# A projection's short unit put last, one ring of eight send slots for two streams, and a new split of the DMA issues between ScalarE and SyncE

## The chip, the cores and the metric

The kernel runs as one program on the 8 cores of one Trainium2 chip. Each core has TensorE (PE in the profile), VectorE (DVE), ScalarE (ACT), GpSimd (POOL) and SyncE (SP); 16 DMA engines move its data. A DMA is begun by an instruction in the order of SP or of ACT. The metric is the device time of the slowest core, in microseconds. A time of this kernel can be told from another when they differ by about 0.5%, some 7 us.

## What is computed

One layer of a hybrid block over 2048 latent and 128 context tokens of width 1024. The parts that matter here:

```python
xn = rms_norm(x, p['g_norm1']) * (1 + scale1) + shift1
proj = xn @ p['w_in']                       # 2560 channels: x_r, y_r (512 each), hy_in (1536)
xc = dwconv1d(x_r, ...)                     # 4 taps
h_f = rglru(xc, h0_f, ..., False)           # gates, then a scan over all tokens, per direction
h_b = rglru(xc, h0_b, ..., True)
o_r = (h_f + h_b) * gelu(y_r)
hy = dwconv1d(hy_in, ...)                   # 3 taps
v, x1, x2 = split(hy)
k_f = hyena_filter_fft(...)                 # filters: hidden @ w3, times decay, then FFT
z = x1 * fft_long_conv(v, k_f[:, 0], bias0)
z = x2 * fft_long_conv(z, k_f[:, 1], bias1)
o = concat(rms_norm(o_r), rms_norm(z)) @ w_out
x = x + gate1 * o                           # then a gated ConvFFN with w_up and w_down, and a last norm
```

## The kernel before

Three parts run one after the other on every core. `in_proj` (the first 520 us) normalizes all tokens and projects a core's channels; `hyena` (to about 1105 us) makes the long convolutions; `tail` does the output product and the FFN on the core's own window of tokens. Every engine has its own list of instructions in the order of the code; they meet at semaphores (`wait_ge`, `then_inc`). What orders the work around the change is this code order, in `hyena` an order that is written out by hand as strings.

**Projection.** 20 units (`UNITS`), each 128 channels, in four groups `ct` 0 to 3 of five: "x" (input of the recurrence), "y", "o" (the second gate `x2`, needed only in the core's window) and two "h" (`v` and `x1`). A unit is a product of 128 channels with five blocks of tokens (`TILE_BLOCKS`: 512, 512, 512, 384, 256 columns), 24 matmuls each (8 parts of the depth, high and low halves of the values, L987). "y" has one block, "o" block 0 and two lone columns beside the window (`beside_window`, L999). Blocks 1 to 4 read `xh_rest`, `xl_rest`, block 0 `xh_first`, `xl_first`. The last group's order is x, y, o, h, h. ScalarE copies each block from its PSUM bank (`in_banks`) to `padded` (L446); y goes through a gelu to `y_own` (L454). VectorE runs the short convolution (`convolve`, L649 to L685), SP stores the result. The recurrence of a group is woven in: `gate_products` (PE, L1036, 10 matmuls) waits for the convolved x (`x_ready`), ScalarE makes sigmoids (L501) and the decays (L511 to L515), GpSimd weighs the input (L894, L899), VectorE scans (`scan`, L693 to L744). `GATES_IN` ties direction 0 to the first h of a group, direction 1 to the second; in the last group they stand ahead of block number 2 and 0 of these (`LAST_GATES`).

**The turn from projection to hyena.** Hyena's first inputs lie in the memory of `xh_rest` and `xl_rest` (`EARLY_AT`), so they can be loaded only after blocks of the last unit are done. SP waits for 3 blocks of it (`BLOCKS_FIRST`), then begins `load_filter_inputs` (decay 2176 KB, w3, a table, the `hidden` features; L367 to L375), `v` and `first_table` (L382), the last stores, and after the last block `second_table` (2048 KB) and two small tables.

**Hyena.** Two chains share the engines. The filter chain makes the filter of the next turn: `taps` (t, L1376), `f_first` (g, L1380), `f_second` (h, L1388). The convolution chain does 8 turns (4 channel tiles, 2 orders): `turn_rows` (r, L1323), `first` (f, L1331), `second` (s, L1342), `back1` (b, L1350), `turn_pairs` (p, L1358), `back2` (k, L1366). The number behind a letter is the batch. Between g and h, and between f and s, the data cross partitions by way of DRAM: each of 8 batches is copied by ScalarE to a send slot (L1477 `f_sent`, L1471 `hy_sent`), sent (256 KB) and fetched in another shape (256 KB). h0 and s0 wait for all 8 fetches.

```python
if stage == "first_fetch":                      # SP
    sp.wait_ge(sent_done[j % 4], ...)           # the send has landed
    sp.dma_start(spectrum[SLOT_ROWS[j]:P:8], ...)
elif stage == "first_send":                     # SP
    sp.wait_ge(out["first"], turn * 8 + j + 1)  # ScalarE has copied
    sp.dma_start(d["swap_first"][j], sent[:, j % 4])
```

The slots are two rings of four, `sent` and `f_sent`; ScalarE waits before batch j until the send of batch j - 4 has landed. Each send and fetch is begun by SP, the fetch two batches behind its send (`moved`). ScalarE begins the bulk loads: `load_tables` (L0: `back1_table` 2048 KB, gates 1088 KB, two of `w_ada_late` 512 KB), `bulk_middle` (M0: store of z and the next gates, L1209 to L1220) and `bulk_last` (M1: the next v, or decay and w3). The order is `START`, then `FIRST` for turn 0, `BOTH` for turns 1 to 6, `LAST` for turn 7. An "H" is an h of the filter that the turn itself uses, done inside this turn. C0 to C4 are the small context parts, a and A products for the later modulation.

## Time and profile before

| what | value |
|---|---|
| median of three runs | 1434.92 us (1427.84 to 1435.7) |
| the profiled execution | 1433.35 us, its span on the slowest core (2) 1431.5 us |
| spans of the eight cores | 1410.1 to 1431.5 us |
| PE busy | 1257.0 us (88%) |
| DVE, ACT, POOL busy | 63%, 50%, 28% of the span |
| DMA | 195.17 MB, mean 136 GB/s |

A matmul of 512 columns is shown as 0.40 us but starts 0.23 us after the one before it: matmuls overlap, so a stretch is read from the starts. "Idle before" names who ended an engine's wait. SPq and ACTq rows are DMA issues.

### The profile page before, as it was taken

The page shows a single profiled execution, that of the slowest core. Times are in us where ns is not written, and L with a number is a line of the kernel's source. Part 1 is how long each engine was busy: PE and PEld are TensorE (multiplying, and loading weights), DVE is VectorE, ACT ScalarE, POOL GpSimd, SP SyncE. Part 2 cuts the span into 40 slices and gives each one's busy share as a digit, 9 for nine tenths or more (in the row PEclk, how much of TensorE's full clock was granted, in tenths as well). Part 3 has the DMA queues.
Part 4 walks back from the last instruction along what each step waited for, and adds up shares of the span by engine and source line. Part 5 has one row for each costly group of instructions (what it writes and reads, how often), then busy time and mean ns, then how long its engine had stood idle before and what let it go on. Part 6 is the DMA issues. An engine that isn't in the chain of part 4 may idle for free. (4 is left out here: it accounts for less than half of the span.)

```text
span 1431.5 us, 20926 instructions; the slowest of 8 cores (1410.1 to 1431.5 us)
## 1 busy us (share of the span) xinstructions
PE 1257.0 (88%) x7908; PEld 1064.2 (74%) x7908; DVE 896.9 (63%) x1451; ACT 711.0 (50%) x1266; POOL 406.5 (28%) x376
## 2 busy tenths in 40 slices
PE   5498999999999956699999998997978957999996
PEld 1276777777778654487878887886858847999996
DVE  5678468578569481445555655554443866999853
ACT  4563551551451722365757675664655435544541
POOL 4254322322323310021303213130313466223201
PEclk9589999999999988799999999999987989999999
DMA  8540011121111079655676848566542422444560
GB/s 265 174 147 30 31 55 67 38 65 49 52 61 40 6 178 278 188 170 188 187 218 195 256 148 245 192 191 202 162 153 89 155 73 74 148 148 136 163 202 32
DMA packets 125460, 195.17 MB, mean 136 GB/s; under 512 B 16622, under 2 KB 87662, under 8 KB 121710
## 3 DMA queue, kind: packets, MB, share of 16 engines
q1 hardware_dynamic: 116720, 158.63, 36.6%
q10 hardware_dynamic: 8640, 35.20, 7.6%
q8 instruction: 64, 1.05, 0.3%
q14 instruction: 36, 0.29, 0.1%
HBM read 146.63 MB, written 46.96 MB: 135 GB/s over the span
## 5 line engine op out<-in xcount | busy, mean ns | idle before, releaser
L1539 POOL TENSOR_TENSOR early<-early,home 128x512 f32<-128x512 f32 x64 | 86.6, 1357 | 329.8 <-ACT early L1487 329.6
L1805 PE MATMUL tail_banks<-tail_in_hi,tail_w_split 128*128 128x272 f32 (+1 forms) x656 | 148.8, 317 | 0.8 <-POOL tail_w_split L1973 0.8
L987 PE MATMUL in_banks<-xh_rest,in_w_hi 128*128 128x512 f32 (+2 forms) x384 | 137.9, 359 | 0.0
L987 PE MATMUL in_banks<-xl_rest,in_w_hi 128*128 128x512 f32 (+2 forms) x384 | 135.2, 352 | 0.0
L987 PE MATMUL in_banks<-xh_rest,in_w_lo 128*128 128x512 f32 (+2 forms) x384 | 135.2, 352 | 0.0
L446 ACT ACTIVATE padded<-in_banks 128x384 f32<-128x384 f32 (+1 forms) x80 | 33.7, 466 | 173.2 <-PE in_banks L987 76.0
L1805 PEld LDWEIGHTS tail_banks<-tail_in_hi,tail_w_split 128*128 128x128 f32 x656 | 112.6, 189 | 1.1 <-issue 1.0
L1599 DVE TENSOR_TENSOR hy_by_channel<-filter_bank,early 128x512 f32<-128x512 f32 x64 | 44.2, 691 | 108.8 <-PE filter_bank L1380 56.2
L1805 PE MATMUL tail_banks<-tail_in_lo,tail_w_split 128*128 128x272 f32 (+1 forms) x328 | 103.9, 317 | 0.0
L1342 PEld LDWEIGHTS conv_bank<-hy_spectrum,early 128*128 128x128 f32 x512 | 67.3, 205 | 34.2 <-issue 27.9
L2070 DVE SCALAR_TENSOR_TENSOR ffn_hidden<-grid,tail_early,ffn_hidden 128x256 f32<-128x256 f32 x176 | 87.3, 496 | 7.7 <-ACT grid L1935 2.2
L1342 PE MATMUL conv_bank<-hy_spectrum,early 128*128 128x128 f32 x512 | 72.4, 293 | 21.0 <-DMA hy_spectrum<-swap_first_dram 15.3
L1388 PE MATMUL filter_bank<-f_spectrum,early 128*128 128x128 f32 x512 | 70.5, 288 | 21.5 <-issue 18.2
L1477 ACT ACTIVATE f_sent<-filter_bank 128x512 f32<-128x512 f32 x64 | 38.2, 597 | 102.2 <-PE filter_bank L1380 62.1
L1606 DVE COPY home<-filter_bank 64x512 f32<-64x512 f32 x64 | 44.5, 695 | 68.7 <-ACT home L1499 43.9
L1388 PEld LDWEIGHTS filter_bank<-f_spectrum,early 128*128 128x128 f32 x512 | 63.8, 199 | 31.4 <-issue 29.0
L1376 PEld LDWEIGHTS filter_bank<-early 128*128 128x128 f32 x512 | 64.7, 199 | 30.0 <-issue 24.5
L1376 PE MATMUL filter_bank<-early 128*128 128x128 f32 x512 | 68.1, 285 | 15.3 <-PEq L333 14.5
L987 PEld LDWEIGHTS in_banks<-xl_rest,in_w_hi 128*128 128x128 f32 x384 | 72.3, 188 | 8.7
L987 PEld LDWEIGHTS in_banks<-xh_rest,in_w_lo 128*128 128x128 f32 x384 | 72.2, 188 | 8.8
L987 PEld LDWEIGHTS in_banks<-xh_rest,in_w_hi 128*128 128x128 f32 x384 | 72.2, 188 | 8.7
L987 PE MATMUL in_banks<-xh_first,in_w_hi 128*128 128x512 f32 x160 | 70.8, 442 | 8.8 <-POOL in_w_lo L140 5.1
(251 smaller groups left out, 3245.2 us busy)
## 6 DMA issues: line engine op xcount, KB each, us to landing
swap_f_first_dram<-f_sent SPq DMA_DIRECT2D x64, 256.0 KB, 6.1
f_spectrum<-swap_f_first_dram SPq DMA_DIRECT2D x64, 256.0 KB, 6.0
swap_first_dram<-hy_sent SPq DMA_DIRECT2D x64, 256.0 KB, 3.9
hy_spectrum<-swap_first_dram SPq DMA_DIRECT2D x64, 256.0 KB, 4.7
tail_early<-w_up_in SPq DMA_DIRECT2D x29, 512.0 KB, 4.0
in_w_whole<-w_in_in SPq DMA_DIRECT2D x20, 512.0 KB, 4.1
home<-x_rows_in SPq DMA_DIRECT2D x17, 512.0 KB, 8.2
pre_dram<-in_result SPq DMA_DIRECT2D x8, 1088.0 KB, 5.5
```

The lines of the kernel that those rows point to most:

```text
L446: last = nc.scalar.activation(padded[:, to:to + width], bank[:, first:first + width], ACT.Copy)
L987: last = pe.matmul(by_tile(out, b), weight[:, u, k], in_block(first, rest, b, k), start=(k == 0 and j == 0), stop=(k == KM - 1 and j == 2))
L1342: last = pe.matmul(four(bank)[:, q], second_t[:, g], spectrum[:, g], start=True, stop=True)
L1376: last = pe.matmul(four(bank)[:, q], hidden[:, rt * P:rt * P + P], w3[:, f_order(order, turn)], start=True, stop=True)
L1388: last = pe.matmul(four(bank)[:, q], second_t[:, 4 * j + q], f_spectrum[:, 4 * j + q], start=True, stop=True)
L1477: nc.scalar.activation(f_sent[:, j % 4].rearrange("p q c -> p (q c)"), filtered, ACT.Copy).then_inc(out[stage], 1)
L1539: nc.gpsimd.tensor_tensor(swapped[:, j % 2], swapped[:, j % 2], f_im[:, 4 * j:4 * j + 4], ALU.mult).then_inc(cross_ready, 1)
L1599: nc.vector.tensor_tensor(flat4(taps[:, j % 2]), filtered, flat4(decay[:, 4 * j:4 * j + 4]), ALU.mult).then_inc(out[stage], 1)
L1606: nc.vector.tensor_copy(to[64:128], filtered[64:128])
L1805: last = pe.matmul(out, weight[:, slot, i], value(k), start=(first and i == 0 and j == 0), stop=(final and i == tiles - 1 and j == 2))
L2070: last = nc.vector.scalar_tensor_tensor(out=lat, in0=grid[:, f % 2, dy:dy + OWN_LAT // GRID_W, dx:dx + GRID_W], scalar=tap_weight(f, dy, d ...
```

## The change

1. In the last group the order is x, y, h, h, o. The last unit (o, number 19) has one block; its two lone columns (`beside_window`, now into `norm_banks`, semaphore `beside_done`) are made inside unit 18. Unit 18, an h, takes its blocks in the order 1, 2, 3, 4, 0.
2. SP begins the filter inputs after two blocks of unit 18 and `beside_done`, `second_table` and two small tables after three, all ahead of the last stores.
3. The last o unit is convolved by ScalarE (three taps of 514 columns, `last_unit`) and GpSimd instead of VectorE; GpSimd also makes the last group's sum and product with y.
4. One ring of eight slots, `sent`, is used by both streams. ScalarE waits, before first j, for the filter's send from slot j, and before f_first j for the convolution's.
5. ScalarE begins the sends; SP begins the fetches and all bulk loads. `load_tables` is three stages: L0 (`back1_table`), L1 (gates), L2 (`w_ada_late`).
6. START, FIRST, BOTH and LAST are new orders.

```diff
-KINDS = ["xyhoh"] * (CT - 1) + ["xyohh"]
+KINDS = ["xyhoh"] * (CT - 1) + ["xyhho"]
+ROTATED = [1, 2, 3, 4, 0]
...
-            return {"y": 1, "o": 2}.get(UNITS[n][0], NB)
+            return 1 if n == N_IN - 1 else {"y": 1, "o": 2}.get(UNITS[n][0], NB)
+        def block_order(n):
+            return ROTATED if n == N_IN - 2 else range(blocks(n))
...
-                sp.wait_ge(wb["block_done"], blocks_before(N_IN - 1) + BLOCKS_FIRST)
+                sp.wait_ge(wb["block_done"], blocks_before(N_IN - 2) + 2)
+                sp.wait_ge(beside_done, 1)
                 load_filter_inputs()
                 load_first_turn(["v", "first_table"])
+                sp.wait_ge(wb["block_done"], blocks_before(N_IN - 2) + 3)
+                load_first_turn(["second_table", "ctx_rolled_table", "ctx_back_table"])
                 store_mixed(CT - 1)
                 sp.wait_ge(state_done, 2 * CT)
                 sp.dma_start(d["states"], states[:]).then_inc(states_stored, 16)
-                store(N_IN - 1)
-                sp.wait_ge(wb["block_done"], blocks_before(N_IN))
-                load_first_turn(["second_table", "ctx_rolled_table", "ctx_back_table"])
+                store(N_IN - 2)
+                store_last()
...
+                        if n == N_IN - 2 and done == 2:
+                            pe.wait_ge(wb["ready"], N_IN)
+                            pe.wait_ge(gate_done, gate_number(CT, 0, 0, 0) - 2)
+                            beside_window(last_beside, (N_IN - 1) % 2, True)
...
-START = in_order("t0 t1 g0 C1 t2 r0 t3 g1 g2 g3 t4 g4 t5 g5 t6 g6 r1 t7 g7 L0 f0 C4 f1 f2 f3 r2 h0 f4 f5 h1 r3 f6 h2 "
-                 "h3 f7 h4 h5 h6 h7")
+START = in_order("t0 C1 t1 g0 g1 t2 g2 t3 g3 t4 t5 g4 t6 g5 t7 g6 r0 r1 g7 L0 f0 L1 f1 f2 f3 r2 r3 h0 f4 h1 f5 h2 C4 "
+                 "f6 f7 h3 h4 L2 h5 h6 h7")
-BOTH = in_order("r0 r1 f0 f1 f2 f3 t0 r2 H4 f4 t1 f5 H5 r3 H6 C0 f6 H7 f7 g0 C1 t2 t3 g1 t4 g2 C2 g3 t5 t6 M0 t7 g4 "
-                 "s0 a0 g5 s1 A0 s2 g6 b0 g7 s3 s4 a1 b1 s5 b2 A1 s6 s7 b3 b4 b5 a2 b6 A2 b7 a3 p0 p1 p2 A3 p3 p4 C3 "
-                 "p5 k0 h0 h1 k1 p6 M1 p7 C4 k2 h2 h3 k3")
+BOTH = in_order("r0 r1 f0 f1 f2 C0 f3 t0 t1 r2 r3 H4 C1 f4 f5 H5 H6 H7 t2 f6 f7 g0 C2 g1 M0 t3 g2 a0 t4 g3 t5 g4 g5 "
+                 "t6 t7 s0 g6 s1 A0 g7 s2 b0 s3 a1 s4 b1 A1 s5 b2 s6 s7 a2 b3 b4 b5 A2 b6 b7 a3 p0 p1 p2 p3 A3 k0 p4 "
+                 "k1 C3 h0 p5 h1 C4 p6 p7 h2 M1 k2 h3 k3")
...
-        sent = sb("hy_sent", [P, 4, 4, P])
+        sent = sb("hy_sent", [P, 8, 4, P])
...
-                        sp.wait_ge(sent_done[j % 4], sends_before("first", j, turn, f_turn) * 16 + 16)
+                        sp.wait_ge(sent_done[j], turn * 16 + 16)
...
+                    if stage == "first_send":
+                        act.wait_ge(out["first"], turn * 8 + j + 1)
+                        nc.scalar.dma_start(d["swap_first"][j], sent[:, j]).then_inc(sent_done[j], 16)
+                    elif stage == "f_first_send":
+                        act.wait_ge(out["f_first"], f_turn * 8 + j + 1)
+                        nc.scalar.dma_start(d["swap_f_first"][j], sent[:, j]).then_inc(f_sent_done[j], 16)
...
-                        if sends_before(stage, j, turn, f_turn):
-                            act.wait_ge(sent_done[j % 4], sends_before(stage, j, turn, f_turn) * 16)
+                        act.wait_ge(f_sent_done[j], turn * 16 + 16)
```

What moves, at three places. First ScalarE in the last group of the projection, from the gelu of y on. `padded` rows are evictions of blocks to the buffer of the short convolution, `home` rows with `in_norm_banks` are sigmoids of gates. Before, o's block and its two columns stand between y and the first h:

```order
L454 ACTIVATE y_own<-in_banks 128x402
L446 ACTIVATE padded<-in_banks 128x384
L446 ACTIVATE padded<-in_banks 128x128
L476 ACTIVATE padded<-in_banks 128x1 x2
L446 ACTIVATE padded<-in_banks 128x384
L446 ACTIVATE padded<-in_banks 128x128
L446 ACTIVATE padded<-in_banks 128x512
L501 ACT_TABLE_LOAD
```

Now y is followed by the first two blocks of the first h and the gates of direction 0:

```order
L488 ACTIVATE y_own<-in_banks 128x402
L480 ACTIVATE padded<-in_banks 128x384
L480 ACTIVATE padded<-in_banks 128x128
L480 ACTIVATE padded<-in_banks 128x512
L556 ACT_TABLE_LOAD
L556 ACTIVATE home<-in_norm_banks,params 128x512 x3
```

The o unit has left this place and is ScalarE's last work of the projection.

Second, SP's list from `v` (`early<-pre_dram`) on to the first sends or fetches of hyena. Before:

```order
L382 DMA early<-pre_dram 128x2176
L382 DMA early<-first_table_in 128x128
L347 DMA mixed_dram<-home 128x384
L347 DMA mixed_dram<-home 128x18
L435 DMA states_out<-rg_states 128x8
L352 DMA pre_dram<-in_result 128x2176
L382 DMA early<-second_table_in 128x4096
L382 DMA early<-ctx_rolled_table_in 128x256
L382 DMA early<-ctx_back_table_in 128x256
```

Behind these the sends and fetches of the filter chain alternate, and those of the convolution chain follow:

```order
L1279 DMA swap_f_first_dram<-f_sent 128x512 x3
L1270 DMA f_spectrum<-swap_f_first_dram 16x32x128
L1279 DMA swap_f_first_dram<-f_sent 128x512
L1270 DMA f_spectrum<-swap_f_first_dram 16x32x128
L1279 DMA swap_f_first_dram<-f_sent 128x512
L1270 DMA f_spectrum<-swap_f_first_dram 16x32x128
```

Now the tables stand ahead of the stores, and the o unit's window is stored last:

```order
L414 DMA early<-pre_dram 128x2176
L414 DMA early<-first_table_in 128x128
L414 DMA early<-second_table_in 128x4096
L414 DMA early<-ctx_rolled_table_in 128x256
L414 DMA early<-ctx_back_table_in 128x256
L373 DMA mixed_dram<-home 128x384
L373 DMA mixed_dram<-home 128x18
L470 DMA states_out<-rg_states 128x8
L378 DMA pre_dram<-in_result 128x2176
L388 DMA pre_own_dram<-home 128x384
L388 DMA pre_own_dram<-home 128x18
```

and hyena's list begins with two tables, all eight fetches of the filter, and only then `back1_table` and the gates:

```order
L1338 DMA early<-ctx_forward_table_in 128x512
L1339 DMA back_table<-back_table_in 128x64
L1314 DMA f_spectrum<-swap_f_first_dram 16x32x128 x8
L1317 DMA early<-back_table_in 128x4096
L1274 DMA early<-pre_dram 128x2176
L1304 DMA hy_spectrum<-swap_first_dram 16x32x128 x8
L1322 DMA early<-w_ada_late_in 128x1024
L1322 DMA wada_late<-w_ada_late_in 128x1024
```

Third, ScalarE in turn 2 from the last f batch on. Before, M0 stands behind four g batches:

```order
L1471 ACTIVATE hy_sent<-conv_bank 128x512
L1477 ACTIVATE f_sent<-filter_bank 128x512 x4
L1220 DMA mixed_dram<-hy_z 128x384
L1220 DMA mixed_dram<-hy_z 128x18
L1209 DMA early<-pre_dram 128x2176
L1477 ACTIVATE f_sent<-filter_bank 128x512
L1486 ACTIVATE early<-conv_bank 64x512
```

Now:

```order
L1530 ACTIVATE hy_sent<-conv_bank 128x512
L1516 DMA swap_first_dram<-hy_sent 128x512
L1536 ACTIVATE hy_sent<-filter_bank 128x512
L1519 DMA swap_f_first_dram<-hy_sent 128x512
L1536 ACTIVATE hy_sent<-filter_bank 128x512
L1519 DMA swap_f_first_dram<-hy_sent 128x512
```

Each copy to a slot is followed by its send, and M0's bulk DMAs are gone from ScalarE.

## Rows read from the trace of the kernel before

**Rows 1.** The cores: span, mean granted clock of TensorE.

```profile
core 2: 1431.5 us, clock 0.936
core 7: 1410.1 us, clock 0.946
```

**Rows 2.** Core 2 by stretch: busy us per engine, granted clock, DMA share, GB/s.

```profile
520.00:535.00 15.00, 1.12 (x5) 1.15 (x6) 9.62 (x24) 0.00 (x0) 0.00 (x0) 0.62 1.10 222
535.00:565.00 30.00, 23.78 (x109) 16.16 (x107) 5.96 (x9) 8.30 (x18) 0.00 (x0) 0.85 0.90 260
565.00:582.00 17.00, 0.00 (x0) 0.00 (x0) 0.00 (x0) 1.30 (x3) 0.00 (x0) 0.59 0.98 295
656.00:1041.00 385.00, 361.77 (x2938) 306.96 (x2937) 206.92 (x363) 246.26 (x471) 82.83 (x72) 0.98 0.66 198
```

**Rows 3.** Timeline of PE, start of hyena: start, us, line, [idle before].

```profile
519.10 0.28 PE L987 MATMUL in_banks<-xh_rest,in_w_lo 128*128 128x256 f32 x1
533.88 3.68 PE L1376 MATMUL filter_bank<-early 128*128 128x128 f32 x16 [14.50 <-PEq L333]
582.19 2.05 PE L1388 MATMUL filter_bank<-f_spectrum,early 128*128 128x128 f32 x8 [18.22 <-issue]
597.47 0.27 PE L1396 MATMUL ctx_bank<-ident,early 128*128 128x128 f32 x1
612.45 1.06 PE L1342 MATMUL conv_bank<-hy_spectrum,early 128*128 128x128 f32 x8
```

**Rows 4.** Timeline of PE, last group of the projection.

```profile
443.01 0.40 PE L987 MATMUL in_banks<-xh_first,in_w_hi 128*128 128x512 f32 x1
448.61 0.16 PE L999 MATMUL in_banks<-xh_rest,in_w_hi 128*128 128x2 f32 x1
451.90 0.71 PE L987 MATMUL in_banks<-xh_first,in_w_hi 128*128 128x512 f32 x1 [0.56 <-POOL in_w_lo L140]
487.37 2.74 PE L1036 MATMUL in_norm_banks<-home,gate_w 128*128 128x512 f32 x6
495.23 0.58 PE L987 MATMUL in_banks<-xh_first,in_w_hi 128*128 128x512 f32 x1
```

**Rows 5.** Timelines of DVE and ACT, last group of the projection.

```profile
458.58 3.46 DVE L685 SCALAR_TENSOR_TENSOR home<-wrapped,params,home 128x8 f32<-128x8 f32 x8
444.37 0.51 ACT L454 ACTIVATE y_own<-in_banks 128x402 f32<-128x402 f32 x1
469.13 2.68 ACT L501 ACTIVATE home<-in_norm_banks,params 128x512 f32<-128x512 f32 x5
```

**Rows 6.** Timelines of SP and ACT: DMA issues at hyena's start, an eviction.

```profile
512.40 0.33 SPq L367 DMA_DIRECT2D early<-decay_in  x1
549.88 0.58 SPq L1270 DMA_DIRECT2D f_spectrum<-swap_f_first_dram  x1
559.70 0.39 ACTq L1238 DMA_DIRECT2D early<-back_table_in  x1
560.13 0.45 ACTq L1209 DMA_DIRECT2D early<-pre_dram  x1
974.64 2.06 ACT L1471 ACTIVATE hy_sent<-conv_bank 128x512 f32<-128x512 f32 x4 [0.90 <-PE conv_bank L1331]
```

**Rows 7.** Waits, 590 to 1110 us: who waited for whom, us in total, times, longest.

```profile
ACT f_sent L1477 <- DMA swap_f_first_dram<-f_sent: 34.2, 7, 10.8
PE conv_bank L1342 <- DMA hy_spectrum<-swap_first_dram: 15.3, 6, 7.4
PE conv_bank L1342 <- DVE hy_spectrum L1572: 5.7, 6, 1.7
```

**Rows 8.** Timelines of PE and ACT in turn 6.

```profile
1002.75 2.05 PE L1342 MATMUL conv_bank<-hy_spectrum,early 128*128 128x128 f32 x8 [7.41 <-DMA hy_spectrum<-swap_first_dram]
992.75 0.94 ACTq L1209 DMA_DIRECT2D early<-pre_dram  x1
1003.28 0.60 ACT L1477 ACTIVATE f_sent<-filter_bank 128x512 f32<-128x512 f32 x1 [10.85 <-DMA swap_f_first_dram<-f_sent]
```

More of the change, by code:

```diff
@@ L161, with read_after @@
     EARLY_AT[_name] = slice(_at, _at + _width)
-BLOCKS_FIRST = 3
-READ_FIRST = (sum(TILE_BLOCKS[BLOCKS_FIRST - 1]) - DIRECT) * TILE_WORDS
-assert EARLY_AT["first_table"].stop <= READ_FIRST and EARLY_AT["decay"].stop <= EARLY_WORDS // 2 + READ_FIRST
+ROTATED = [1, 2, 3, 4, 0]
+def read_after(count):
+    return (sum(TILE_BLOCKS[ROTATED[count - 1]]) - DIRECT) * TILE_WORDS
+assert EARLY_AT["ctx_back_table"].stop <= read_after(2) and EARLY_AT["decay"].stop <= EARLY_WORDS // 2 + read_after(2)
+assert EARLY_AT["second_table"].stop <= EARLY_WORDS // 2 + read_after(3)
 assert EARLY_AT["ctx_tmp"].stop <= EARLY_WORDS
@@ L319, in first_bank @@
         def first_bank(n):
-            return NB - blocks(n) if UNITS[n][0] == "o" else 0
+            return NB - 2 if UNITS[n][0] == "o" else 0
         def bank_user(n, bank):
@@ L327, in bank_user, with ends @@
             before = max(m for m in range(n) if first_bank(m) <= bank < first_bank(m) + blocks(m))
-            return blocks_before(before) + bank - first_bank(before) if before >= 2 else bank_user(2, bank)
+            return blocks_before(before) + list(block_order(before)).index(bank - first_bank(before)) if before >= 2 else bank_user(2, bank)
         def gate_number(ct, direction, gate, b):
             return ((2 * ct + direction) * 2 + gate) * NB + b
+        def ends(t, m, column, kind=None):
+            at, own_width = (HALO_LAT, OWN_LAT) if m == LAT else (CTX_AT + HALO_CTX, OWN_CTX)
+            if kind == "h" and m == LAT:
+                row, x = divmod(at + column, GRID_W)
+                at, own_width, column = x // HALF_ROW * (SEQ_LAT // 2) + row * HALF_ROW, OWN_LAT // 2, x % HALF_ROW
+            return t[:, at + column:at + column + (CORES - 1) * own_width + 1:own_width]
         with nc.Block() as block:
@@ L466, in evict @@
                         act.wait_ge(x_ready, x_before(n))
-                    for b in range(blocks(n)):
-                        if n in GATES_IN and b == GATES_IN[n][2] and not ahead:
+                    for done, b in enumerate(block_order(n)):
+                        if n in GATES_IN and done == GATES_IN[n][2] and not ahead:
                             gates(*GATES_IN[n][:2])
@@ L617, in _ @@
                 own = Steps(dve, tap_done)
-                wrap0 = PARAMS["wrap"][0]
-                at_end, elsewhere, not_kept = (params[:, wrap0 + j * CORES:wrap0 + j * CORES + CORES] for j in range(3))
-                def ends(t, m, column, kind=None):
-                    at, own_width = (HALO_LAT, OWN_LAT) if m == LAT else (CTX_AT + HALO_CTX, OWN_CTX)
-                    if kind == "h" and m == LAT:
-                        row, x = divmod(at + column, GRID_W)
-                        at, own_width, column = x // HALF_ROW * (SEQ_LAT // 2) + row * HALF_ROW, OWN_LAT // 2, x % HALF_ROW
-                    return t[:, at + column:at + column + (CORES - 1) * own_width + 1:own_width]
                 def convolve(n):
@@ L733, in scan @@
                     nc.vector.tensor_copy(states[:, ct, direction:direction + 1], h[:, end:end + 1]).then_inc(state_done, 1)
-                    if direction:
+                    if direction and ct < CT - 1:
                         for _, at in WINDOW_PARTS:
@@ L1077, in moved @@
             out.append((stage + "_send", j))
[L1078 to L1079 removed]
+            if j >= 2:
+                out.append((stage + "_fetch", j - 2))
             if j == 7:
[L1081 removed]
+                out += [(stage + "_fetch", 6), (stage + "_fetch", 7)]
     return out
@@ L1255, in _, with load_filter_inputs, load_v, load_gates @@
             @block.sync
             def _(sp):
+                def load_filter_inputs(ct):
+                    sp.dma_start(decay[:], d["decay"][ct]).then_inc(decay_loaded, 16)
+                    sp.dma_start(w3[:], d["mlp_w3"][ct]).then_inc(w3_loaded, 16)
+                def load_v(ct):
+                    sp.dma_start(v[:], d["pre"][ct]).then_inc(v_loaded, 16)
+                def load_gates(ct, order):
+                    if order == 0:
+                        sp.dma_start(gates[:], d["pre"][ct + CT]).then_inc(gates_loaded, 16)
+                    else:
+                        for of, to in WINDOW_PARTS:
+                            sp.dma_start(gates[:, to], d["pre_own"][ct][:, of]).then_inc(gates_loaded, 16)
```

205 lines of the change are left out of this document (118 added, 87 removed).

## The prediction, made before the changed kernel was run

> **What bounds the kernel now.** I read the spans of the cores first. The slowest core is core 2; the fastest is 21 us shorter at a clock 0.01 higher [rows 1]. So the device time is core 2's, 1431.5 us of span in an execution of 1433.35 us, 1.85 us around it. The median of the runs shown, 1434.92, is 0.1% above it; I count against 1433.35.
>
> Then the busy time by stretch. The reader is to see that TensorE is nearly full in hyena's steady turns and nearly empty at its start: from 656 to 1041 us PE is busy 361.8 of 385.0 us, so 23.2 us are idle in six turns, but in the 15 us after the projection it is busy 1.1 us, and in the 17 us to 582 not at all, while the DMA engines' share is 1.10, 0.90 and 0.98 [rows 2]. Transfers bound the start, matmuls bound the turns. The timeline of PE puts the two holes in place: 14.5 us until the first taps at 533.88, and 18.2 us until h0 at 582.19, which needs the last of eight fetches [rows 3]. In these holes the granted clock is 0.62 and 0.59, in the turns 0.98 [rows 2]; the 16 taps matmuls after the first hole take 3.68 us [rows 3].
>
> **The change, part by part.** I follow three landmarks: end of the projection, h0, s0 of turn 0 (612.45 [rows 3]). What comes after s0 is the same matmuls as before and is counted as a whole.
>
> *Projection.* The matmuls are the same, so only waits move. One block of 512 columns takes 448.61 - 443.01 = 5.6 us, the two lone columns 451.90 - 448.61 = 3.3, one set of gates with its waits 495.23 - 487.37 = 7.9 [rows 4]; blocks of 384 and 256 columns I take as 4.2 and 2.8. y ends at 443.0 in both kernels. Now an h follows, whose block 0 needs the bank that the gelu of y frees at 444.37 + 0.51 = 444.9 [rows 5]. Two blocks end at 456.1. The gates that stand next need the convolved x, and VectorE finishes it at 458.58 + 3.46 = 462.0 [rows 5]: 6 us of idle PE that o's 8.9 us filled before. From there: gates 469.9, three blocks 482.5, gates 490.4, blocks 1 and 2 of unit 18 501.6, columns 504.9, then 4.2 + 2.8 + 5.6 + 5.6 to 523.1. Before it was 519.10 + 0.28 = 519.4 [rows 3]. So this part costs 3.7 us by itself. The new work of ScalarE and GpSimd for unit 19 (three passes and a few edges) comes after 523 and lies beside the wait for loads; without that cover ScalarE's three passes of 514 columns alone would be 1.8 us, by the 0.60 us of a copy of 512 [rows 8], and GpSimd's part comes on top.
>
> *First loads.* SP began the filter inputs at 512.40 [rows 6]; now it may at 504.9, 7.5 us sooner. The taps started 533.88 - 512.40 = 21.5 us after the issue; the loads and their order are unchanged, so they start at 526.4, and 3.3 us of hole are left of 14.5.
>
> *From the taps to h0.* Before, the first fetch was issued at 549.88, when the stores had landed, and h0 came 32.3 us later [rows 3, 6]. In that time ScalarE put 2048 + 1088 + 1024 KB of `back1_table`, gates and `w_ada_late` beside the fetches (issues from 559.70 [rows 6]). At the 295 GB/s of rows 2 these 4.26 MB are 14.4 us, and now they stand behind the last fetch in SP's list. The ring of four also stopped g batches; it goes. I take the first fetch at 546: 16 us after the taps would be 542.4, and the last store now leaves later. 32.3 less 14.4, less about 6 for the three sends between the fetches and the ring, gives some 12 us: h0 at 558. Bounds: 554, if the eight fetches take 2.1 MB at 295 GB/s and a landing; 574.7, if everything only slides by 7.5.
>
> *To s0.* 30.3 us lay between h0 and s0, without a wait at s0 [rows 3]; 15.3 of them are to the end of START, and the batches ahead of s0 in FIRST are seven t and five g as before. That gives 588. What must have moved by then: the 4.26 MB, most of the convolution's sends and fetches (4.2 MB), five g sends (1.3 MB), 9.8 MB or 33 us, 591. I take 589: **23.5 us gained at s0**.
>
> *The turns.* For: PE waited 15.3 us in all at s0 for the spectrum and 5.7 at later s batches, ScalarE 34.2 us for a free f slot [rows 7]. Turn 6 shows how they hang together: at 992.75 ScalarE issues the gates, 1088 KB, beside the last fetches, s0 comes 7.4 us late, and ScalarE stands 10.85 us before an f slot [rows 8]. With eight slots and the gates behind the fetches in SP's list most of this should go: 0 to 21 us, I take 11. Against: each of 128 sends now costs ScalarE time. Four copies in a row take 2.06 us, 0.49 each, since they overlap [rows 6]; a send waits for its copy to end and then takes an issue of 0.39 to 0.45 us [rows 6], so the next copy comes about 0.5 us later: 8 us a turn. ScalarE is busy 246 of 385 us [rows 2], 41 of the 64 us of a turn, so 49: still less than PE. But from r0 to f7 it has four r, eight f with sends and four H of two copies: 4 x 0.5 + 8 x 1.0 + 4 x 1.2 = 14.8 us, where PE, at 1.06 us for a batch of eight matmuls [rows 3], has four H, three t and four pairs of f, 11.7, and four r at half of that, 13.8 in all. PE may wait 1 us a turn for it; as the copies come in bunches I allow up to 2.5, 17 in seven turns, and take 6. Net 5 gained, between 21 gained and 17 lost.
>
> The sum: 1433.35 - 23.5 - 5 = **1404.9 us**.
>
> By a rule of the Trainium skill, "DMA: Bandwidth & Descriptors", section "Issuing engines are not separate DMA queues", DMAs begun by different engines run on the same 16 engines and interleave, so beginning them elsewhere saves only issue time. By it the send's move brings no bandwidth; a share of 0.98 to 1.10 in the start agrees. The sum counts none: its gain is from order. The same page, "Queues, rings and completion order", has each DMA engine take turns between the rows of SP and ScalarE; the late s0 of turn 6, with ScalarE's gates beside SP's fetches, agrees. By this rule the sends would now pass the bulk loads, and the fetches of f batches would stand behind the gates of their turn.
>
> **Rivals.**
> - *The turns give nothing, the start does* (ScalarE's sends hold f and H batches): for it speaks 14.8 against 13.8 us above; against it that the new order spreads them. 1433.35 - 23.5 + 6 = 1416.
> - *The turns give all that they can*: every wait at s0 gone and the sends hidden in ScalarE's idle 36%. 1433.35 - 23.5 - 19 = 1391.
> - *The start is bound by bytes, not by their order.* h0 slides only with the issue, by 7.5 us, since DMA share is already 1; the start then gives 7.5, or the last store (which needs ScalarE and GpSimd after 523) holds the first fetch as late as before. Against it: 4.26 MB that h0 does not need stood ahead of it. 1426 less up to 3.
> - *Slower.* ScalarE becomes the engine that sets the turn: if the 0.5 us of each send lay wholly on the path, 128 x 0.5 = 64 us, less 23.5 and 11: 1463. It decides from (23.5 + 11) / 128 = 0.27 us of each send on the path. Against it: 23 us of ScalarE idle in each turn.
> - That the change does nothing is hardly possible: the code order decides, and the holes are on every landmark.
> A page's rule that a change of the issuing engine only saves issue time (the Trainium skill, "DMA: Bandwidth & Descriptors", "Issuing engines are not separate DMA queues") would favour the byte-bound rival, which is worked out above without it.
>
> **How the numbers follow.** My forecast (1398 to 1411) gets 0.46, turns without gain 0.20, all of the turns 0.13, bound by bytes 0.13, slower 0.05, anything else (a new stall near 1430) 0.03. The first three and part of the neighbours between make 0.8: 1388 to 1421. A measurement tells 7 us; so faster means below 1427.8: 0.90, within 0.05, slower 0.05.
>
> **What would show it.** In the changed profile: PE idle some 6 to 8 us between y and the gates of direction 0; the projection's last matmul near 523; decay issued near 505 and taps near 526; h0 near 558 with `back1_table` issued after the last filter fetch; s0 near 589; clock above 0.8 in most of the start. In the turns no wait of ScalarE for slots, waits at s0 under 5 us in sum, and waits of PE for ScalarE's copies up by some 6 us. I am wrong if the first fetch waits for the last store beyond 550, if the loads of the filter inputs take more than 21.5 us beside the earlier stores, or if ScalarE's copies leave PE without banks.

## The result, and the profile after

The changed kernel takes 1450.05 us (median of four runs, 1445.72 to 1451.18); the kernel before took 1432.96 beside it (1427.84 to 1435.7). The ratio is 1.011, with an interval of 1.0083 to 1.0136: slower by 1.1%, some 16 us, where 1405 us was forecast. The time fell outside the range. Some executions of a program on all eight cores run in a slower state, at a lower clock on some cores; every ratio here compares executions outside of it.

The view of the cores again, span and mean granted clock; these are the slowest core and two of the others. The device time is now core 5's. The mean over the eight cores went from 1419.5 to 1430.4 us, 11 more, and the slowest core from 1431.5 to 1449.4, 18 more: the cores also lie further apart.

```profile
core 2: 1410.6 us, clock 0.944
core 5: 1449.4 us, clock 0.928
core 7: 1415.0 us, clock 0.941
```

Core 5 by stretch, in the columns of [rows 2]:

```profile
520.00:535.00 15.00, 5.26 (x24) 4.62 (x23) 9.85 (x14) 2.84 (x7) 4.77 (x6) 0.72 1.14 251
565.00:582.00 17.00, 10.62 (x65) 8.73 (x66) 8.66 (x14) 8.90 (x19) 0.00 (x0) 0.80 1.01 298
656.00:1041.00 385.00, 356.83 (x2740) 296.02 (x2740) 182.47 (x339) 231.29 (x436) 86.89 (x68) 0.94 0.66 190
```

At the start PE works where it stood idle. In the turns PE is busy 356.8 of 385 us, little less than before, but gets through 2740 matmuls instead of 2938, and the granted clock is 0.94 instead of 0.98. (The stretch holds somewhat other steps in the two kernels, so this is a first sign and no price.) The busy share hardly shows this loss; the count and the clock do.

The landmarks of core 5, timeline of PE, as in [rows 3] and [rows 4]:

```profile
458.18 4.11 PE L1107 MATMUL in_norm_banks<-home,gate_w 128*128 128x512 f32 x5 [1.93 <-DVE home L730]
531.50 2.05 PE L1433 MATMUL filter_bank<-early 128*128 128x128 f32 x8 [9.74 <-PEq L359]
568.25 3.36 PE L1445 MATMUL filter_bank<-f_spectrum,early 128*128 128x128 f32 x16 [12.37 <-issue]
```

and the issues of SP that answer to [rows 6]:

```profile
504.89 0.32 SPq L378 DMA_DIRECT2D pre_dram<-in_result  x1
505.33 0.35 SPq L399 DMA_DIRECT2D early<-decay_in  x1
508.55 11.13 SPq L407 DMA_DIRECT2D early<-hidden_dram  x1
520.35 3.04 SPq L407 DMA_DIRECT2D early<-hidden_dram  x1
546.60 14.28 SPq L1314 DMA_DIRECT2D f_spectrum<-swap_f_first_dram  x8
560.92 0.64 SPq L1317 DMA_DIRECT2D early<-back_table_in  x1
```

Over the eight cores, by their timelines of PE, the mean of s0 of turn 0 went from 609.9 to 596.7 us. But from there to s0 of turn 7 the mean went from 445.3 to 470.4 us. A gain of 13 us at the start and a loss of 25 us in seven turns. From s0 of turn 7 to the end nothing changed (364.4 and 363.3 us).

The waits of core 5 from 590 to 1110 us, as in [rows 7]:

```profile
PE conv_bank L1399 <- DMA hy_spectrum<-swap_first_dram: 19.5, 7, 4.9
ACT hy_sent L1530 <- ACT hy_sent L1530: 11.5, 25, 0.5
PE conv_bank L1388 <- ACT early L1525: 4.8, 6, 2.6
PE ctx_bank L1460 <- ACT early L1565: 4.5, 1, 4.5
```

ScalarE waits for no free slot any more. PE waits 19.5 us for the spectrum. The slowest core before, core 2, had 15.3, but core 5 itself had only this:

```profile
PE conv_bank L1342 <- DMA hy_spectrum<-swap_first_dram: 4.4, 4, 2.2
```

The mean over the cores shows it too: the idle time of PE right before s0, summed over the eight turns, went from 4.4 to 11.1 us. This wait was to go, and it grew.

The larger part of the loss is in no list of waits. This is core 7 from s0 of turn 5 to s0 of turn 6, first in the kernel before, then in the changed one (columns of [rows 2]):

```profile
920.20:981.30 61.10, 59.63 (x495) 50.98 (x494) 34.55 (x63) 41.43 (x79) 12.22 (x12) 1.00 0.66 198
```

```profile
924.60:993.00 68.40, 66.91 (x495) 55.74 (x494) 32.38 (x63) 42.08 (x79) 13.50 (x12) 0.90 0.60 180
```

The same 495 matmuls, 1.5 us idle in both, and 7.3 us more; all of it is clock (61.10 us at 1.00, 68.40 at 0.90). In slices of 3 us the place is seen: first before, then after.

```profile
948.00:951.00 3.00, 3.00 (x30) 3.00 (x29) 0.94 (x2) 2.40 (x5) 0.39 (x1) 1.00 0.00 0
951.00:954.00 3.00, 3.00 (x29) 3.00 (x28) 2.61 (x7) 2.28 (x8) 0.00 (x0) 1.00 0.44 93
```

```profile
948.00:951.00 3.00, 3.00 (x25) 3.00 (x24) 0.44 (x2) 0.60 (x1) 0.39 (x1) 0.83 0.23 81
951.00:954.00 3.00, 3.00 (x15) 3.00 (x15) 0.79 (x3) 0.00 (x0) 0.39 (x1) 0.50 0.00 0
954.00:957.00 3.00, 3.00 (x17) 3.00 (x16) 0.44 (x2) 1.61 (x4) 0.00 (x0) 0.54 0.00 0
963.00:966.00 3.00, 3.00 (x18) 3.00 (x19) 1.62 (x4) 0.97 (x2) 0.35 (x1) 0.60 0.00 0
966.00:969.00 3.00, 2.96 (x10) 1.09 (x8) 0.00 (x0) 1.19 (x2) 0.04 (x1) 0.50 0.00 0
```

A clock of 0.50 is the lower of the two levels, 1.2 GHz; PE is busy all the time and does half as much. What PE did there is in its timeline, first before, then after; `back_table<-...` rows with 12 columns are the k steps of order 1, `filter_bank<-f_spectrum` the h steps, `ident,hy_by_channel` the p steps.

```profile
945.20 0.61 PE L1358 MATMUL conv_bank<-ident,hy_by_channel 128*128 128x128 f32 x4
945.64 1.85 PE L1366 MATMUL conv_bank<-back_table,hy_spectrum 128*128 128x12 f32 x16
947.35 2.03 PE L1388 MATMUL filter_bank<-f_spectrum,early 128*128 128x128 f32 x16
949.22 1.85 PE L1366 MATMUL conv_bank<-back_table,hy_spectrum 128*128 128x12 f32 x16
```

```profile
944.36 0.64 PE L1497 MATMUL ctx_bank<-wada_late,act_c 128*32 128x128 f32 x16
945.20 2.04 PE L1415 MATMUL conv_bank<-ident,hy_by_channel 128*128 128x128 f32 x16 [0.20 <-ACT hy_by_channel L1549]
947.22 1.93 PE L1423 MATMUL conv_bank<-back_table,hy_spectrum 128*128 128x12 f32 x16
949.00 0.67 PE L1415 MATMUL conv_bank<-ident,hy_by_channel 128*128 128x128 f32 x4
949.51 3.02 PE L1423 MATMUL conv_bank<-back_table,hy_spectrum 128*128 128x12 f32 x16
953.38 1.91 PE L1445 MATMUL filter_bank<-f_spectrum,early 128*128 128x128 f32 x8
```

Before, 16 h matmuls stand between the first two k steps; after, four p matmuls do, and the second k step takes 3.02 us instead of 1.85. PE was never idle for more than 0.26 us at once in the 10 us ahead of it, so the fall goes with the order of the steps and not with a wait. Over all eight cores the turns of order 1 (from s0 of turn 1, 3 or 5 to the next s0, 24 of them) show it thus: before, none has a clock under 0.945; after, 19 of 24 have.

### The profile page after: what moved, and what is told of

The parts are those of the page before. It is cut to its first block and busy times, and to the rows that moved or that the text cites. A ratio compares the mean times of both kernels' runs of the same rounds, so it can differ in the third digit from the quotient of the medians.

```text
span 1449.4 us, 20924 instructions; the slowest of 8 cores (1410.6 to 1449.4 us)
## 1 busy us (share of the span) xinstructions
PE 1283.7 (89%) x7908; PEld 1078.8 (74%) x7908; DVE 886.5 (61%) x1433; ACT 717.4 (49%) x1271; POOL 427.0 (29%) x386
## 5 line engine op out<-in xcount | busy, mean ns | idle before, releaser
L1598 POOL TENSOR_TENSOR early<-early,home 128x512 f32<-128x512 f32 x64 | 92.9, 1454 | 328.0 <-ACT early L1546 328.0
L1399 PE MATMUL conv_bank<-hy_spectrum,early 128*128 128x128 f32 x512 | 76.7, 301 | 19.7 <-DMA hy_spectrum<-swap_first_dram 19.5
L1399 PEld LDWEIGHTS conv_bank<-hy_spectrum,early 128*128 128x128 f32 x512 | 70.4, 212 | 31.4 <-issue 29.6
L1445 PEld LDWEIGHTS filter_bank<-f_spectrum,early 128*128 128x128 f32 x512 | 67.6, 209 | 23.4 <-issue 19.3
L140 POOL TENSOR_TENSOR in_w_hi<-in_w_whole,zero 128x1024 fp32r<-128x1024 f32 x20 | 45.1, 2257 | 111.4 <-PE in_banks L1054 83.0
```

The source lines that it names most:

```text
L140: nc.gpsimd.tensor_tensor(wb["hi"][:, u], wb["whole"][:], wb["zero"], ALU.add).then_inc(wb["hi_ready"], 1)
L1399: last = pe.matmul(four(bank)[:, q], second_t[:, g], spectrum[:, g], start=True, stop=True)
L1445: last = pe.matmul(four(bank)[:, q], second_t[:, 4 * j + q], f_spectrum[:, 4 * j + q], start=True, stop=True)
L1598: nc.gpsimd.tensor_tensor(swapped[:, j % 2], swapped[:, j % 2], f_im[:, 4 * j:4 * j + 4], ALU.mult).then_inc(cross_ready, 1)
```

## Experiments

The table gives, of each kernel, the ratio to the kernel before measured on the same chip, and of the profiled run means over the cores: s0 of turn 0, from there to s0 of turn 7, the length of a turn of order 1 with PE's idle time in it, and how many of the 24 had a clock under 0.945 (a line drawn for this table only). e9 to e12 ran on a chip on which all times are some 10 us longer (before: 1443.09) and clocks a little lower throughout, so of them the ratios count.

```
kernel                          ratio (95% interval)      s0     s0-s0(7)  order-1 turn, idle   low clock
before                          1                         609.9  445.3     62.6   2.5            0 of 24
after                           1.0110 (1.0083-1.0136)    596.7  470.4     69.2   3.1           19
e1  projection alone            0.9993 (0.9962-1.0025)    605.9  449.3     62.9   2.6            0
e2  hyena stage alone           1.0127 (1.0074-1.0180)    601.1  467.8     68.7   3.9           14
e3  after, SyncE sends          1.0019 (0.9985-1.0054)    593.0  459.7     67.0   2.5           13
e4  after, old order            0.9969 (0.9938-1.0001)    597.1  455.8     64.8   4.3            0
e5  e4 with SyncE sends         0.9894 (0.9867-0.9921)    597.5  441.5     61.6   1.6            0
e6  after, old last stretch     1.0002 (0.9978-1.0025)    595.4  457.2     65.4   4.0            0
e7  after, old head of turn     1.0087 (1.0064-1.0111)    598.8  469.4     67.9   4.4           13
e8  e5 with changed start       0.9925 (0.9895-0.9955)    597.2  444.8     61.9   1.7            0
e9  e1 with ring of eight       0.9897 (0.9866-0.9928)    606.2  435.6     62.3   1.5            2
e10 e6 with SyncE sends         0.9891 (0.9869-0.9913)    593.9  455.2     64.8   2.5            2
e11 e10, a0 behind s0           0.9876 (0.9835-0.9917)    592.5  443.5     62.1   0.9            2
e12 after, k0 k1 back           1.0103 (1.0057-1.0149)    595.2  467.9     68.3   3.9            9
e13 after, k, h, C3, C4 back    1.0023 (1.0006-1.0039)    593.5  456.7     65.5   4.0            0
e14 after, a, A, b back         1.0133 (1.0097-1.0169)    594.6  467.6     67.9   3.2           14
e15 after, h, C4 back           1.0075 (1.0047-1.0103)    596.3  462.9     67.1   3.9            3
e16 what gave time, together    0.9842 (0.9809-0.9874)    590.8  436.9     61.6   1.7            0
```

**e1, the projection's part alone.** The parts of the diff above the strings of steps; the hyena stage is the old one.

> The kernel before with the changed projection alone (small unit last, its work on ScalarE and GpSimd, the early loads); the hyena stage as it was. Both theories agree here: no turn is touched, so s0 of turn 0 to the end should take what it took before (820 us on core 5 from 612.6 to 1421.8 and what lies behind it), and the taps start at about 531.5 instead of 534.6 on core 5. Expected: 3 to 8 us faster than before (1425 to 1430). If the time came out above 1433, the projection part would be a cause of the slowdown.

The 3 to 8 us expected did not come: the part gives nothing that can be measured. Its earlier taps (530.0 us instead of 533.7 in the mean) reach s0 as 4 us, and the turns differ by as much the other way. Nor is it a cause of the loss.

**e2, the hyena stage alone**, behind the projection of before.

> The changed hyena stage alone (orders, ring of eight, sends by ScalarE, bulk loads by SyncE) behind the old projection. If the whole loss lies in the turns, as both theories say: s0 to s0 of turns 0 to 7 at 458 to 486 us over the cores as in the changed kernel (441 to 455 before), time 1450 to 1456. If the projection parts disturbed the turns, it would be nearer 1433.

As slow as the whole change, by two executions: the loss is in this part.

**e3, sends by SyncE.** In `batch` of SP, and out of ScalarE's:

```diff
+elif stage == "first_send":
+    sp.wait_ge(out["first"], turn * 8 + j + 1)
+    sp.dma_start(d["swap_first"][j], sent[:, j]).then_inc(sent_done[j], 16)
+elif stage == "f_first_send":
+    ...
```

> The changed kernel with all sends of both first stages begun by SyncE again, at their places in its list, everything else kept. Theory A (sends on ScalarE's queue travel beside the spectrum fetches and delay them, PE waits for the last fetch up to 4.9 us a turn and its clock falls behind it): the waits for the spectrum fall from 19.5 us on core 5 to under 7, s0 to s0 of turns 0 to 7 back to about 450 us, time 1415 to 1430. Theory B (the new order of steps costs the time, whoever begins the sends): waits stay within 3 us of 19.5 and the time stays at 1445 to 1455.

The ratio comes down from 1.0110 to 1.0019, 0.9% below the changed kernel, so the sends by ScalarE do cost. But neither theory has it right. The wait that theory A named did not move; core 5, waits of PE:

```profile
PE conv_bank L1405 <- DMA hy_spectrum<-swap_first_dram: 19.6, 7, 8.2
```

**e4, the old order** (with ScalarE's sends and all else as changed):

```diff
-START = in_order("t0 C1 t1 g0 g1 ... L0 f0 L1 f1 ... h4 L2 h5 h6 h7")
+START = in_order("t0 t1 g0 C1 t2 ... L0 L1 L2 f0 C4 ... h6 h7")
...
```

and `FIRST`, `BOTH`, `LAST` word for word as before.

> The changed kernel with the four strings of steps of the kernel before, and the sends still with ScalarE, the ring still of eight, the bulk loads still with SyncE. Theory A (ScalarE's sends beside the fetches): still slow in the turns, 1440 to 1455, waits for the spectrum over 15 us. Theory B (the order): turns back to about 445 us, time 1420 to 1432.

0.9969, 1.4% below the changed kernel: theory B's side. The low clock is gone, and so are most of the waits for the spectrum. A turn still has 4.3 us of idle PE, where 2.5 were before; core 5 shows for what:

```profile
PE conv_bank L1388 <- ACT early L1525: 16.3, 20, 3.7
PE conv_bank L1399 <- DMA hy_spectrum<-swap_first_dram: 2.1, 3, 1.5
```

**e5, the old order and SyncE's sends.** e4 with the edit of e3.

> The changed projection, the ring of eight and the bulk loads on SyncE kept; the four strings of steps as before and all sends begun by SyncE. Theory C (the new order of steps costs granted clock in the turns of order 1; ScalarE's sends cost a further 2 us of PE idle time in each turn; the ring and the bulk loads give the early start): s0 of turn 0 at 588 to 600, s0 to s0 of turns 0 to 7 at 441 to 455 as before with the mean clock at 0.97 or more, time 1413 to 1425. Theory D (the early start was made by ScalarE's sends): s0 of turn 0 back at 598 to 610, time 1428 to 1434.

1416.35, faster than both kernels by over 1%. The same wait on core 5:

```profile
PE conv_bank L1394 <- ACT early L1525: 6.2, 9, 1.6
```

So sends on ScalarE's queue make its next copies (of the r steps, L1525) late, 10 us in all on this core, by which PE's f steps wait. Two copies to slots (L1530) in a row start 0.49 us apart in e5 and 1.06 us apart in e4, with a send between them (medians over the cores). That is 0.76% from e5 to e4, 11 us. In the order of the change this wait is small with either engine (4.8 us on core 5, 2.9 in e3): there the sends' 0.9% is seen as 4 us at s0 and as more turns at a low clock (19, and 13 in e3), and how they bring these about stays open. s0 of turn 0 is the same with either engine (597.5 and 597.1), so theory D falls. By the Trainium skill, "DMA: Bandwidth & Descriptors", "Issuing engines are not separate DMA queues", a DMA begun elsewhere runs on the same 16 DMA engines and saves only the issue; these two starts agree.

**e6, the old last stretch; e7, the old head.** In e6 each string is as changed up to s7 and as before behind it:

```diff
-a2 b3 b4 b5 A2 b6 b7 a3 p0 p1 p2 p3 A3 k0 p4 k1 C3 h0 p5 h1 C4 p6 p7 h2 M1 k2 h3 k3
+b3 b4 b5 a2 b6 A2 b7 a3 p0 p1 p2 A3 p3 p4 C3 p5 k0 h0 h1 k1 p6 M1 p7 C4 k2 h2 h3 k3
```

(`BOTH` is shown; `FIRST` and `LAST` alike.) e7 has the old steps up to s7 and the changed last stretch, with A2 one step later, behind b6; its `START` is the changed one with r3 behind f5, as in e8.

> The changed kernel with only the last stretch of each turn (from b3 through the p, h and k steps) in the order of before; the head of the turn and all else as changed, sends with ScalarE. Theory C1 (the order of the p, h, k stretch brings the clock down): clock of the turns of order 1 back at 0.97 to 1.00 from 0.86 to 0.92, 4 to 8 us off each of the three such turns, time 1425 to 1440; waits for the spectrum before s0 stay. Theory C2 (the order of the head, r, f, H, g, t, does it): clock still 0.86 to 0.93 there, time 1445 to 1455.

> The counterpart: the head and the middle of each turn (r, f, H, t, g, s) in the order of before, the last stretch (p, h, k) as changed, sends with ScalarE. Theory C1: waits for the spectrum before s0 fall under 3 us in all as in the old order, but the clock in turns of order 1 still falls to 0.86 to 0.93; time 1440 to 1450. Theory C2: clock back at 0.97 or more, time 1428 to 1436.

Theory C1 holds. Core 7 in a turn of order 1, e6 first, then e7:

```profile
664.20:726.70 62.50, 60.69 (x493) 50.82 (x494) 31.82 (x63) 42.08 (x79) 13.49 (x12) 1.00 0.63 188
```

```profile
927.00:994.40 67.40, 63.19 (x494) 53.27 (x493) 34.40 (x63) 41.82 (x79) 12.14 (x12) 0.95 0.62 178
```

The last stretch costs 1.1% (after against e6), 15 us, and the clock falls only where it is the changed one. The wait before s0 goes with the head of the turn: PE's idle time right before s0, over eight turns, is 11.1 us in the changed kernel and 11.4 in e6, which has the changed head, but 1.9 in e4 and 1.7 in e7, which have the old one. e7 gained little by it (1.0087 against 1.0110, the intervals overlap).

**e8, the changed start on e5**: `START` as changed, with r3 behind f5 as the old chain of banks wants it.

> As the kernel with the old order and SyncE's sends, but with the changed string for the start (r3 where the old chain has it). Theory C: the start of the changed kernel gains no more or up to 5 us over the old start string, s0 of turn 0 at 584 to 598, turns as before: 1410 to 1423, the best of all. If the start string itself costs clock or waits, it is slower than its twin by up to 5 us.

0.9925 against e5's 0.9894, and s0 at 597.2 against 597.5: no gain, and within the intervals no sure loss. The start string alone does nothing that can be measured.

**e9, the ring alone**: the changed projection, and in the old hyena stage only

```diff
-sent = sb("hy_sent", [P, 4, 4, P])
+sent = sb("hy_sent", [P, 8, 4, P])
...
-f_sent = sb("f_sent", [P, 4, 4, P])
```

with the waits of the changed kernel on a slot.

> The changed projection and, in the hyena stage of before, only the shared ring of eight slots: orders, sends by SyncE and bulk loads on ScalarE stay as before. Theory E (the ring gives the early start: the copies of the filter's first stage no longer wait for a send to land): s0 of turn 0 at 590 to 602 over the cores as in the kernel with old order and SyncE's sends, time 1412 to 1422. Theory F (the bulk loads' move to SyncE gives it, or gives it in part): s0 of turn 0 back at 600 to 610, time 1428 to 1436.

0.9897, where e1 has 0.9993 and e5 0.9894. In the ratio that is theory E: the ring of eight gives 1.0%, 14 us, and the bulk loads' move to SyncE nothing. By place it is neither theory. s0 of turn 0 came at 606.2, not at 590 to 602. From the first taps on, the means over the cores are:

```
                             taps to h0   taps to s0   s0 to s0 of turn 7
before                       46.7         76.2         445.3
e1                           46.4         75.9         449.3
e9 (e1 and the ring)         44.5         73.9         435.6
e5 (and bulk loads by SP)    37.2         67.7         441.5
after                        36.0         66.1         470.4
```

So the ring gives some 2 us at the start and most of its time in the turns, and the bulk loads' move gives some 6 to 7 us at the start and loses about as much in the turns. The split rests on one profiled run of each, and e9's was on the other chip; e1 and e5, on one chip, give the 8 to 9 us at the start together.

**e10, e6 with SyncE's sends; e11, one step moved in it:**

```diff
-... g1 M0 t3 g2 a0 t4 g3 t5 g4 g5 t6 t7 s0 g6 s1 A0 ...
+... g1 M0 t3 g2 t4 g3 t5 g4 g5 t6 t7 s0 a0 g6 s1 A0 ...
```

> The changed head of each turn and the changed start string, the last stretch (p, h, k) as before, and all sends begun by SyncE. If the tail's order costs the clock (shown with ScalarE's sends) and ScalarE's sends cost 1 to 2 us a turn, this is 10 us or more below its twin with ScalarE's sends (1436): 1418 to 1428. The last fetch before s0 should still take 6 to 7 us, as it does under the changed head whoever sends.

> As the kernel above, with one step moved: a0 (the tile of the late adaptation, whose copy on ScalarE begins a 512 KB load of the next tile) stands behind s0 instead of between g2 and t4. Theory G (that load travels beside the last fetch of the spectrum and makes it late): the fetch goes from a median of 6.9 us to 4 to 5 us, the wait before s0 goes to under 1 us a turn, 1 to 3 us off each of six turns, time 6 to 15 us below its twin. Theory H (it is the six sends of the next filter and the gates beside it): the fetch stays at 6 to 7 us, time within 3 us of the twin.

e10 is 1.1% below e6, though on the other chip: once more the sends. In e11 the mechanism of theory G is seen. The waits of core 5, e10 and then e11:

```profile
PE conv_bank L1405 <- DMA hy_spectrum<-swap_first_dram: 10.6, 7, 4.5
```

```profile
PE conv_bank L1405 <- DMA hy_spectrum<-swap_first_dram: 1.2, 1, 1.2
```

The issues in turn 2 of core 5 in e10 show the two side by side, the 512 KB load of ScalarE and the last three fetches of SP, of which the last (at 712.15) was issued 0.9 us behind that load:

```profile
711.21 0.34 ACTq L1583 DMA_DIRECT2D early<-w_ada_late_in  x1
708.72 3.96 SPq L1304 DMA_DIRECT2D hy_spectrum<-swap_first_dram  x3
```

The last fetch landed 6.0 us after its issue there and 3.4 us in e11, where that load begins behind s0. The last fetch's median over the 56 turns was 4.2 us before, 7.0 after, 6.8 in e10, 4.0 in e11, and PE's idle time right before s0 over eight turns went from 11.7 us in e10 to 4.0 in e11. This agrees with the Trainium skill, "DMA: Bandwidth & Descriptors", "Queues, rings and completion order", by which a DMA engine takes turns between the rings it has work for: a load on ScalarE's queue is not held back by SP's list. The time itself followed by 0.15% only, where 0.4 to 1% was expected, and the intervals overlap; the size of this gain stays open, though the seven turns of the profiled run are 11.7 us shorter in the mean.

**e12 to e15, which steps bring the clock down.** e12 moves k0 and k1 back behind p5 in all strings; e13 moves in `BOTH` also h0, h1, h2, C3 and C4 to their old places; e15 moves h0, h1, h2 and C4 and leaves k0 and k1 early. In both M1, at which SP begins bulk loads, comes ahead of p7 by it. e14 moves only a2, A2, A3 and the b steps.

```diff
-after ... p3 A3 k0 p4 k1 C3 h0 p5 h1 C4 p6 p7 h2 M1 k2 h3 k3
+e12   ... p3 A3 p4 C3 h0 p5 k0 h1 k1 C4 p6 p7 h2 M1 k2 h3 k3
+e13   ... p3 A3 p4 C3 p5 k0 h0 h1 k1 p6 M1 p7 C4 k2 h2 h3 k3
+e15   ... p3 A3 k0 p4 k1 C3 p5 h0 h1 p6 M1 p7 C4 k2 h2 h3 k3
```

> The changed kernel with only k0 and k1 moved back behind p5 as in the kernel before (before p4 and p5 in the change); everything else as changed, sends with ScalarE. Theory C1a (the early k steps are what brings the clock down in the turns of order 1): clock there back at 0.97 to 1.00, time 1432 to 1442. Theory C1b (it is the place of the h, C and A steps in that stretch): clock stays at 0.86 to 0.93 there, time 1445 to 1453.

> The changed kernel with k0, k1, h0, h1, h2, C3, C4 of the turns of the middle string as before; a2, A2, A3 and the first b steps as changed; sends with ScalarE. Theory P (the h and C4 steps, spread between the p and k steps, bring the clock down, alone or with the early k): clock of the turns of order 1 at 0.97 or more, time 1434 to 1442. Theory Q (the a and A steps ahead of the stretch do it): clock at 0.86 to 0.93, time 1445 to 1455.

> The counterpart: a2, A2, A3 and b3 to b5 of the middle string as before, the k, h, C3, C4 steps as changed. Theory P: clock at 0.86 to 0.93, 1445 to 1455. Theory Q: clock at 0.97 or more, 1434 to 1442.

> The changed kernel with h0, h1, h2 and C4 of the middle string where they stood before (behind p5, p7 and k2), k0, k1 and the a steps as changed. Theory P1 (the h and C4 steps alone bring the clock down): clock at 0.97 or more, 1434 to 1442. Theory P2 (only both together with the early k do it, or Q): clock at 0.86 to 0.93 in some of these turns, 1443 to 1455.

e14 (1.0133) leaves the loss and 14 low turns, so theory Q falls. e12 (1.0103) leaves the time as it is, with 9 low turns (on the chip where even the old last stretch has 2), so the early k steps alone are not the cause, and C1a falls. e15 has 3 low turns instead of 19, and the mean clock of its turns of order 1 is 0.961 instead of 0.915; its ratio, 1.0075, is lower too, but the intervals overlap. e13 has all that e6 took (none low, mean 0.987, 1.0023). Core 7 in e13:

```profile
786.10:849.00 62.90, 60.71 (x495) 50.85 (x494) 32.36 (x64) 42.04 (x79) 13.81 (x12) 1.00 0.68 193
```

So it takes both moves. In the turns counted here e15 and e13 differ in the place of k0 and k1 alone, and e12 and e13 in that of h0, h2, C4 and M1. With h0 h1 together between k0 and k1, and h2 h3 together between k2 and k3, the clock stayed up. That it is the h steps, and not C4 or M1 that moved with them, is likely from the timelines above but was not run by itself. Why the chip grants less there, these runs don't tell.

**e16, what gave time, together**: SyncE's sends, the ring, the changed start, the changed head of `FIRST` with its old last stretch, `BOTH` and `LAST` as before.

> What gave time, together: changed projection, ring of eight, all sends by SyncE, bulk loads by SyncE, the changed start string and the changed head of the first turn with its old last stretch, and all later turns in the order of before. Start as in the runs with the changed start and first turn (s0 of turn 0 about 4 to 8 us ahead of its twin with the old start), turns as in that twin: 1408 to 1418, ratio 0.983 to 0.989. If the start's gain is given back in the first turn (68 us instead of 62), the ratio stays at 0.989 to 0.993.

0.9842, 1.6% below the kernel before, as expected, with s0 of turn 0 at 590.8. It is the lowest ratio of all, by three executions; its interval (0.9809 to 0.9874) overlaps those of e5 and e9 to e11. The slowest core of the profiled run:

```profile
core 1: 1403.3 us, clock 0.945
```

## Why the prediction was wrong

It said 1404.9 and was 45 us off, and the sign was wrong. The step that failed most was to count everything behind s0 as the same matmuls as before; three more terms were mis-sized. Taken by its steps:

*Projection.* The end was to slip by 3.7 us and did not (520.0 before, 520.4 after, mean of the cores). On core 5 PE stood 1.93 us ahead of the gates, not 6: the convolved x was ready at 458, not 462. `decay` at 505.33 was the number forecast, but by luck. PE had made the two columns by 501.9, not 504.9, and SP was still held by the store of unit 17 ahead of `decay` in its list, which waited for VectorE:

```profile
SPq L378 <- DVE in_result L730: 51.9, 1, 51.9
```

*First loads.* "The loads and their order are unchanged, so they start at 526.4" failed: 531.5. The loads now stand beside the store of unit 17, begun 0.4 us before them and not 4 us, and one issue of SP for `hidden` took 11.13 us, where in the kernel before it took this on core 2:

```profile
517.29 6.92 SPq L375 DMA_DIRECT2D early<-hidden_dram  x1
```

Over the cores it went from 5.5 to 10.0 us in the mean. The condition was named (more than 21.5 us: it was 26.2).

*Taps to h0.* The first fetch at 546 was right (546.60), `back1_table` behind the last fetch too, and the mechanism held: with the bulk loads behind the fetches h0 came sooner, so the rival *The start is bound by bytes*, with 7.5 us for the start, does not fit either. But the term was too large. The forecast took 16.7 us off this stretch (48.3 to 31.6) and the mean over the cores fell by 10.7 (46.7 to 36.0); for the bulk loads some 7 us are left of 14.4, by e9 and e5. h0 came at 568.25 on core 5, not 558. h0 to s0 then took 29.3 us, 31 forecast. At s0: 13.2 us gained in the mean instead of 23.5. Late taps and this mis-sized term, about 5 us each, are 10 of the 45 us.

*The turns, removed waits.* 11 us were to be gained here. One half was right: the slot waits are gone, and the ring gave 14 us in all, some 12 of them in the turns. The other half failed: the waits at s0 were to be under 5 us in sum with the gates behind the fetches in SP's list, and were 19.5 on core 5. The new head of the turn brought another load beside the fetches, `w_ada_late` on ScalarE's queue (a0), which the prediction did not look at; with it behind s0 the wait went (e11). In time the head costs 5 us with the start string (e4 to e6), within the intervals.

*The turns, ScalarE's sends.* Priced at 6; three pairs (e4 and e5, after and e3, e6 and e10) show 0.76, 0.9 and 1.1%, 11 to 16 us. The rival *Slower* had this mechanism, but its bound of 0.27 us of each send was not reached: 11 to 16 us over 128 sends is about 0.1. Another 5 to 10 of the 45.

*The step that was missing.* "What comes after s0 is the same matmuls as before and is counted as a whole." The same matmuls in another order took 15 us more, at the lower clock. None of the rivals held it, though the clock of 0.98 in the turns was read off [rows 2] and the move of the k and h steps stood in the order of the steps. This is the largest term of the error. With the old last stretch the time is that of the kernel before (e6, 1.0002), and so it is with SyncE's sends (e3, 1.0019): with either loss taken away the change costs nothing that can be measured.

The account in device time: projection 0, ring -14, bulk loads 0, sends +11 to +16, last stretch +15, changed head with start (e4 to e6) +5, within its interval: +17 to +22, where +16 was measured. Of the 45 us by which the forecast missed, the start, the sends, the last stretch and the head make 35 to 40. The rest is not placed; the slowest core also stands 19 us above the mean of the cores where it stood 12, and no run shows why.

## What to carry to other kernels

When a tuned program's steps are reordered, the granted clock of each stretch is a term of the sum: compare count of matmuls and clock over the same stretch, since busy time and lists of waits are blind to it. Undo a mixed change part by part before judging it: here 14 us gained by more slots were hidden under two losses of the same size. A landmark that comes at the time forecast can do so for another reason: look at what released it. A send handed to an engine that also copies must be priced by the copies queued behind it, and a bulk load by what its other queue has in flight.

## What the runs showed of the hardware

- With 495 matmuls and 1.5 us of idle time in both, a stretch took 61.10 us at a clock of 1.00 and 68.40 at 0.90; the fall to the lower level (1.2 GHz) came with the order of the steps, when PE had not been idle for more than 0.26 us at once in the 10 us ahead of it.
- One DMA issue of SP (`hidden`, L407) held its queue for 11.13 us beside a store and other loads, the next of the same form for 3.04. In the kernel before, with the store begun 4 us ahead of the loads, the first took 6.92.
- With a 512 KB load on ScalarE's queue issued 0.9 us ahead of it, the last 256 KB fetch of SP's list took 6.0 us, and 3.4 with that load behind s0.
- Two copies of ScalarE in a row started 0.49 us apart, and 1.06 us with a send between them.
